# Five matmuls per weight tile in place of six: tokens in parts of 384 and 192

### What does this kernel compute?

```python
D_MODEL = 2048; SEQ = 512; DEC_BATCH = 8; DEC_SEQ = 8; D_FF = 4 * D_MODEL

def decoder_layer(x, ...):
    h = rmsnorm(x, g_mix_pre)
    rq, rk, rv, rg, dq, dk, dv = mixer_projections(h, w_in, pos)      # h @ w_in, 7168 columns
    ...
    x = x + rmsnorm(mix @ w_out, g_mix_post)
    x = x + rmsnorm(cross_attn(rmsnorm(x, g_mem_pre), mem_k, mem_v, w_mem_q, w_mem_o), g_mem_post)
    x = x + rmsnorm(sq_relu_mlp(rmsnorm(x, g_mlp_pre), w_up, w_down), g_mlp_post)
    return x, ret_sT, dk, dv

def sq_relu_mlp(h, w_up, w_down):
    return jnp.square(jax.nn.relu(h @ w_up)) @ w_down
```

### What does the change do?

The tokens are parted at 384 (TA) and 192 (TB) instead of at 288. High and low activations become two planes of one tensor. For a weight tile, the 384-token part has its three matmuls into the first bank. The 192-token part has one matmul of 2 x 192 columns with the weight's high part, whose moving side reads both planes and whose results lie side by side in the second bank, and one of 192 columns with the weight's low part, added to the first 192. Each eviction adds the two halves of the second bank. VectorE reads one PSUM operand at a time here: it copies the low half to SBUF, adds the high half, and then scales; the scale was part of the eviction before. All weight tiles but those of the memory keys and values and of the down projection go through these functions.

```diff
+TA = 3 * P
+TB = T - TA
...
-        act_lo = sb("act_lo", [P, KC, T], F32R)
+        act = sb("act", [P, 2, KC, T], F32R)
+        act_hi, act_lo = act[:, 0], act[:, 1]
...
+            def fold_copy(y, bank):
+
+                V.tensor_copy(y, bank[:, TB:2 * TB]).then_inc(b_low, 1)
+
+            def fold_add(y, bank, before):
+
+                dve.wait_ge(b_low, before + 1)
+                return V.tensor_tensor(y, y, bank[:, 0:TB], ALU.add)
...
+            def z_scaled(n, b):
+
+                y = z_out[b][:, TA:T]
+                fold_copy(y, G[2 * b + 1])
+                fold_add(y, G[2 * b + 1], n + B_IN).then_inc(b_sum, 1)
+                dve.wait_ge(b_sum, n + 1)
+                return V.tensor_tensor(y, y, rstd_b[:, TA:T], ALU.mult)
+
             def z_take(n, b, stored):
 
                 dve.wait_ge(s_tile, n + (G_IN + EXTRA + 1))
                 if stored is not None:
                     dve.wait_ge(s_zst[b], stored)
-                for half in range(2):
-                    cols = slice(half * TH, (half + 1) * TH)
-                    ins = V.tensor_tensor(z_out[b][:, cols], G[2 * b + half][:, 0:TH], rstd_b[:, cols], ALU.mult)
+                z_scaled(n, b)
+                ins = V.tensor_tensor(z_out[b][:, 0:TA], G[2 * b][:, 0:TA], rstd_b[:, 0:TA], ALU.mult)
                 ins.then_inc(s_evac, 1)
...
-                    for half in range(2):
-                        cols = slice(half * TH, (half + 1) * TH)
-                        ins = V.scalar_tensor_tensor(out=u_t[:, cols], in0=(G if b else bank)[2 * b + half][:, 0:TH], scalar=0.0,
-                                                     in1=rstd_b[:, cols], op0=ALU.max, op1=ALU.mult)
-                    ins.then_inc(s_evac, 1)
+                    both, y = (G if b else bank)[2 * b:2 * b + 2], u_t[:, TA:T]
+                    fold_copy(y, both[1])
+                    V.scalar_tensor_tensor(out=u_t[:, 0:TA], in0=both[0][:, 0:TA], scalar=0.0,
+                                           in1=rstd_b[:, 0:TA], op0=ALU.max, op1=ALU.mult)
+                    fold_add(y, both[1], f * FC + 2 * i + (b + B_MLP)).then_inc(b_sum, 1)
+                    dve.wait_ge(b_sum, f * FC + 2 * i + (b + B2_MLP + 1))
+                    V.scalar_tensor_tensor(out=y, in0=y, scalar=0.0, in1=rstd_b[:, TA:T], op0=ALU.max,
+                                           op1=ALU.mult).then_inc(s_evac, 1)
...
-            def parts(b, k, cols, x_hi, x_lo, out, first, last):
-
-                for n, (w, x) in enumerate(((w_hi, x_hi), (w_hi, x_lo), (w_lo, x_hi))):
-                    for half in range(2):
-                        ins = M(out[half][:, 0:TH], w[b][:, cols], x[:, k, half * TH:(half + 1) * TH],
-                                start=first and n == 0, stop=last and n == 2)
-                return ins
...
+            def parts(b, k, cols, x, out, first, last):
+
+                hi, lo, bank, both = w_hi[b][:, cols], w_lo[b][:, cols], out[0][:, 0:TA], out[1][:, 0:2 * TB]
+                M(bank, hi, x[:, 0, k, 0:TA], start=first, stop=False)
+                M(bank, hi, x[:, 1, k, 0:TA], start=False, stop=False)
+                M(both.rearrange("p (a t) -> p a t", a=2), hi, x[:, :, k, TA:T], start=first, stop=False, skip_group_check=True)
+                M(bank, lo, x[:, 0, k, 0:TA], start=False, stop=last)
+                return M(both[:, 0:TB], lo, x[:, 0, k, TA:T], start=False, stop=last, skip_group_check=True)
```

More of the change, by code:

```diff
@@ L71 @@
 G_MLP = G_MO + KC
+B_IN = 0
+B_OUT = B_IN + ZT
+B_FIN = B_OUT + KC
+B_MQ = B_FIN + KC
+B_MO = B_MQ + MH
+B_MLP = B_MO + KC
+B2_MQ = ZT
+B2_MLP = B2_MQ + MH
 DJ = 4
@@ L203, in program @@
         c_vc1 = sb("c_vc1", [P, DB, MC, P], F32, alias)
-        alias.close()
-        act_hi = sb("act_hi", [P, KC, T], F32R)
-        alias = ExitStack()
+        sb("act_hi_rest", [P, KC * T - MH * T - 3 * DB * MC * P], F32, alias)
         sb("act_lo_hold", [P, MH, T], F32, alias)
@@ L214, in program @@
         alias = ExitStack()
+        sb("act_hi_hold2", [P, KC, T], F32, alias)
         g_row = sb("g_row", [P, D], F32, alias)
         alias.close()
-        act_lo = sb("act_lo", [P, KC, T], F32R)
+        act = sb("act", [P, 2, KC, T], F32R)
+        act_hi, act_lo = act[:, 0], act[:, 1]
         z_out = [sb(f"z_out{b}", [P, T]) for b in range(2)]
@@ L248, in program @@
         r_u = sb("r_u", [P, T], F32, both)
+        r_b = sb("r_b", [P, TB], F32, both)
         st = ExitStack()
@@ L497, in program @@
         u_h = sem("u_h")
+        b_low = sem("b_low")
+        b_sum = sem("b_sum")
         u_l = sem("u_l")
@@ L1064, in y_square_last @@
                 for half in range(2):
-                    cols = slice(half * TH, (half + 1) * TH)
+                    cols = slice(TA, T) if half else slice(0, TA)
                     if half:
@@ L1363, in z_ret @@
                 dve.wait_ge(R_ROT.sem, R_ROT.before("u", k))
-                for half in range(2):
[L1365 to L1370, removed]
+                bank, cols = G[2 * b], slice(0, TA)
+                y, rest = r_b[:], slice(TA, T)
+                fold_copy(y, G[2 * b + 1])
+                V.tensor_tensor(r_t[:, cols], bank[:, cols], rcs[:, 0, cols], ALU.mult)
+                fold_add(y, G[2 * b + 1], n + B_IN).then_inc(b_sum, 1)
+                V.tensor_tensor(r_u[0:64, cols], bank[64:128, cols], rcs[64:128, 1, cols], ALU.mult)
+                V.tensor_tensor(r_u[64:128, cols], bank[0:64, cols], rcs[0:64, 1, cols], ALU.mult)
+                dve.wait_ge(b_sum, n + 1)
+                V.tensor_tensor(r_u[0:64, rest], r_b[64:128, :], rcs[64:128, 1, rest], ALU.mult)
+                V.tensor_tensor(r_u[64:128, rest], r_b[0:64, :], rcs[0:64, 1, rest], ALU.mult)
+                R_ROT.did(V.tensor_tensor(r_t[:, rest], y, rcs[:, 0, rest], ALU.mult), "u")
                 dve.wait_ge(R_ROT.sem, R_ROT.of("u", k))
@@ L1546, in part_take @@
                 dve.wait_ge(s_zst[n % 2], 16 * (ZT // 2 + n // 2))
-                for half in range(2):
-                    cols = slice(half * TH, (half + 1) * TH)
-                    ins = V.tensor_copy(z_out[n % 2][:, cols], G[2 * (n % 2) + half][:, 0:TH])
-                ins.then_inc(s_evac, 1)
+                y, bank = z_out[n % 2][:, TA:T], G[2 * (n % 2) + 1]
+                fold_copy(y, bank)
+                V.tensor_copy(z_out[n % 2][:, 0:TA], G[2 * (n % 2)][:, 0:TA])
+                fold_add(y, bank, n + B_OUT).then_inc(s_evac, 1)
             def r_head(h):
@@ L1675, in y_tiles @@
                             dve.wait_ge(s_tile, j + (tile0 + EXTRA + 1))
[L1676 to L1681, removed]
+                            y = yT[:, j, TA:T]
+                            fold_copy(y, bank[1])
+                            ins = V.tensor_copy(yT[:, j, 0:TA], bank[0][:, 0:TA])
+                            if j == KC - 1:
+                                ins.then_inc(n_ev, 1)
+                            fold_add(y, bank[1], j + B_MO).then_inc(s_evac, 1)
                             if 1 <= j < KC - 1:
@@ L1760, in _ @@
                     dve.wait_ge(s_ypart[n // 2 % 4], 16 * (n // 8 + 1))
[L1761 to L1766, removed]
+                y, z, bank = yT[:, n, 0:TA], yT[:, n, TA:T], G[2 * (n % 2) + 1]
+                V.tensor_tensor(z, z, bank[:, TB:2 * TB], ALU.add).then_inc(b_low, 1)
+                ins = V.tensor_tensor(y, y, G[2 * (n % 2)][:, 0:TA], ALU.add)
+                if n == KC - 1:
+                    ins.then_inc(n_ev, 1)
+                fold_add(z, bank, n + B_FIN).then_inc(s_evac, 1)
                 if n < KC - 1:
@@ L1776, in _ @@
                 dve.wait_ge(s_tile, G_MQ + EXTRA + j + 1)
[L1777 to L1780, removed]
+                y, bank = c_q[:, j, TA:T], q_bank[j][1]
+                fold_copy(y, bank)
+                V.tensor_tensor(c_q[:, j, 0:TA], q_bank[j][0][:, 0:TA], rstd_b[:, 0:TA], ALU.mult)
+                fold_add(y, bank, j + B_MQ).then_inc(b_sum, 1)
+                dve.wait_ge(b_sum, j + B2_MQ + 1)
+                V.tensor_tensor(y, y, rstd_b[:, TA:T], ALU.mult).then_inc(s_evac, 1)
                 if j == 1:
@@ L2017, in _, with part_a, part_b, tile @@
             M = nc.tensor.matmul
-            def parts(b, k, cols, x_hi, x_lo, out, first, last):
-                for n, (w, x) in enumerate(((w_hi, x_hi), (w_hi, x_lo), (w_lo, x_hi))):
-                    for half in range(2):
-                        ins = M(out[half][:, 0:TH], w[b][:, cols], x[:, k, half * TH:(half + 1) * TH],
-                                start=first and n == 0, stop=last and n == 2)
-                return ins
-            def tile(b, width, m, ks, x_hi, x_lo, par, before=None):
+            def part_a(b, k, cols, x, bank, first, last):
+                M(bank[:, 0:TA], w_hi[b][:, cols], x[:, 0, k, 0:TA], start=first, stop=False)
+                M(bank[:, 0:TA], w_hi[b][:, cols], x[:, 1, k, 0:TA], start=False, stop=False)
```

(44 more changed lines are left out.)

### Where does the old version spend its time?

One profiled execution on the slowest core, in us unless ns is written; L12 is line 12 of the kernel. 1 busy time (PEld: TensorE's weight loads), 2 busy tenths in 40 slices (PEclk: granted clock), 3 DMA queues, 4 the chain that ended last, 5 costly groups with the idle time before them and its releaser, 6 DMA issues.

```text
span 3048.8 us, 48281 instructions
## 1 busy us (share of the span) xinstructions
PE 2988.0 (98%) x19986; PEld 2735.4 (90%) x19986; DVE 1300.3 (43%) x1876; ACT 788.7 (26%) x954; POOL 160.5 (5%) x270
## 2 busy tenths in 40 slices
PE   7999999999999999999999999999999999999998
PEld 7899999899899998788989889899898898998977
DVE  5544255455565646566333333333323233233235
ACT  6311123322332333434212112122121121221222
POOL 0000002312312010000000000000000000000000
PEclk9999999999999999999999999999999999999999
DMA  5533535545757452523222222222222222322232
GB/s 186 160 106 106 151 113 167 172 134 172 224 173 240 155 204 79 153 74 118 92 79 73 93 73 83 86 79 83 83 82 83 83 83 83 83 83 83 83 147 88
DMA packets 366679, 357.25 MB, mean 117 GB/s; under 512 B 9702, under 2 KB 296668, under 8 KB 364412
## 3 DMA queue, kind: packets, MB, share of 16 engines
q1 hardware_dynamic: 344696, 269.18, 29.1%
q0 software_dynamic: 21664, 86.75, 8.4%
q10 hardware_dynamic: 228, 0.06, 0.0%
HBM read 307.72 MB, written 48.23 MB: 117 GB/s over the span
## 4 chain that ended last, share of the span: by engine, by line
PE 90%; issue 3%; DVE 3%; DMA 1%; POOL 1%; ACT 1%; DVEq 0%; POOLq 0%; ACTq 0%
PE gemm L2023 55%; PE aux L2630 7%; PE aux L2631 7%; PE aux L2632 7%; PE gemm L2635 2%; PE gemm L2634 2%; PE aux L2132 1%; PE gemm L2109 1%; PE aux L2023 1%; DMA d_vp<-in_cache_diff_v 1%; PE aux L2172 1%; PE aux L2188 1%; DVE act_lo L1276 1%; DMA g_row<-in_norm_mlp_post 1%; PE gemm L2052 0%
## 5 line engine op out<-in xcount | busy, mean ns | idle before, releaser
L2023 PE MATMUL gemm<-act_hi,w_hi 128*128 128x288 f32 x4496 | 982.1, 300 | 3.5 <-DVE act_lo L1724 2.7
L2023 PE MATMUL gemm<-act_hi,w_lo 128*128 128x288 f32 x4496 | 963.2, 296 | 0.0
L2023 PE MATMUL gemm<-act_lo,w_hi 128*128 128x288 f32 x4496 | 963.2, 296 | 0.0
L2023 PEld LDWEIGHTS gemm<-act_hi,w_hi 128*128 128x128 f32 x4496 | 723.0, 189 | 34.4 <-issue 23.2
L2023 PEld LDWEIGHTS gemm<-act_hi,w_lo 128*128 128x128 f32 x4496 | 725.0, 189 | 0.0
L2023 PEld LDWEIGHTS gemm<-act_lo,w_hi 128*128 128x128 f32 x4496 | 724.9, 189 | 0.0
L1259 DVE TENSOR_TENSOR w_lo<-w_raw,w_hi 128x2048 fp32r<-128x2048 f32 x214 | 490.0, 2290 | 467.7 <-ACT w_hi L1204 325.9
L2630 PE MATMUL aux<-w_hi,u_hi 128*128 128x512 f32 x1024 | 399.7, 390 | 6.3 <-DVE w_lo L1259 6.3
L2632 PE MATMUL aux<-w_lo,u_hi 128*128 128x512 f32 x1024 | 398.9, 390 | 0.0
L2631 PE MATMUL aux<-w_hi,u_lo 128*128 128x512 f32 x1024 | 398.9, 390 | 0.0
L1204 ACT ACTIVATE w_hi<-w_raw 128x2048 fp32r<-128x2048 f32 x63 | 120.6, 1914 | 539.5 <-PE aux L2632 539.5
(11 more groups left out here) (345 smaller groups left out, 2084.8 us busy)
## 6 DMA issues: line engine op xcount, KB each, us to landing
w_raw<-in_w_mlp_up SPq DMA_DIRECT2D x64, 1024.0 KB, 6.5
w_raw<-in_w_mlp_down SPq DMA_DIRECT2D x64, 1024.0 KB, 5.1
w_raw<-in_w_in SPq DMA_DIRECT2D x56, 1024.0 KB, 5.8
w_raw<-in_w_out SPq DMA_DIRECT2D x16, 1024.0 KB, 6.4
z_scratch<-z_out SPq DMA_DIRECT2D x56, 288.0 KB, 2.1
r_zin<-z_scratch POOLq DMA_DIRECT2D x8, 1152.0 KB, 6.2
d_z<-z_scratch POOLq DMA_DIRECT2D x12, 576.0 KB, 7.7
xin<-in_x_prompt POOLq DMA_DIRECT2D x6, 1024.0 KB, 7.7
```

Source lines behind the costliest of these rows:

```text
L2023: ins = M(out[half][:, 0:TH], w[b][:, cols], x[:, k, half * TH:(half + 1) * TH], start=first and n == 0, stop=last and n == 2)
```

### How fast was the old version?

| | before |
|---|---|
| time, median of 3 runs | 3051.52 us (3050.09 to 3051.59) |
| span of the profiled execution | 3048.8 us, 48281 instructions |
| TensorE matmul busy | 2988.0 us (98%), 19986 matmuls |
| TensorE weight load busy | 2735.4 us (90%) |
| VectorE busy | 1300.3 us (43%) |
| ScalarE busy | 788.7 us (26%) |
| chain that ended last | PE 90%, of it 55% of the span on line 2023 |
| granted TensorE clock, 40 slices | 9 tenths or more in each |

### Faster or slower?

New time over old: 1.0084, so slower.

The changed kernel takes 3075.16 us (median of 4 runs, 3074.96 to 3076.59) against 3050.81 us for the kernel before, measured beside it: a ratio of 1.0084, 95% interval 1.0072 to 1.0096. It is 24.35 us slower; 3,554 us was predicted.

A forecast was written before the change was run, and what follows sets the result against it. TensorE, 98% busy, was taken as the bound: a tile goes from 797 to 1,015 ns (323 for the 192-column matmul, 692 for four 384-column ones), +218 ns x 2,304 = +502 us, giving 3,554 us, range 3,510 to 3,600.

The forecast's parts named there:

- TensorE bounds the kernel and only its time per tile counts: Wherever the change acts, TensorE was taken as the bound, busy 98% of the span, nearly all on weight tiles' matmuls.
- The sixth matmul's fixed part: Per weight tile, five matmuls in place of six save about 12 ns; times 2,304 tiles, 28 us.
- A 64-column matmul costs 110 ns: Narrow matmuls run at four times 0.42 ns per column; the 192-column one takes 323 ns, a tile 1,015 instead of 797.
- The late start of the second 288-column matmul: Beside two 64-column matmuls in the trace before; taken to show their slowness was not only the records' shape.
- Slower was held likely, at 0.77: Chances given for the whole kernel: slower 0.77, faster 0.2, within 0.2% 0.03.
- the price behind it: Weight tiles: 218 ns more on each of 2,304 tiles, +502 us in all.
- A floor set by the weight load: Alternative for the 192-column matmul: 110 ns as weight-load floor, a tile 802 ns, kernel 3,063 us; no chance of its own.
- The additional evictions cost nothing: Additional evictions fall on VectorE, 43% busy, whose banks alternate; priced at nothing.

### Why the prediction failed

**The main cause, as measured.** The kernel became 24.35 us slower because the new 192-column matmul is shorter than the weight load that runs beside it. TensorE loads the weights of the next matmul during the present one; in these weight tiles, loads of 128 columns begin no less than about 110 ns apart, and 192 columns with the matmul's fixed part are through in 93. The next matmul waits some 20 ns, in nearly all of the 2,304 tiles, which is more than the 13 ns of fixed time that the missing sixth matmul saves. A tile (the work on 128x128 weights) went from 800 to 807 ns, 16 of the 24 us; the additions in the evictions cost about 9. With only the waited-for load halved, from 128 to 64 weight columns, and all moving columns kept, a tile took 788 ns and the kernel 3034.4 us. With the load of another matmul halved, one that runs beside 384 columns, the kernel saved nothing (3096.8 us). The Trainium skill, "TensorE: Matmul & The Clock Gate", section "LDWEIGHTS (loading the stationary operand)", gives a load as the number of weight columns over 1.2 in ns, an estimate of 107 for 128; the 110 ns between load starts agree.

**TensorE bounds the kernel and only its time per tile counts: right for two thirds.** With the addition left out of the evictions, a tile still took 807 ns and the loss was 15.7 us, about 2,304 x 7 ns. The other 9 us are the additions.

**The sixth matmul's fixed part is worth 12 ns a tile, 28 us in all: right.** With the waited-for load halved the five matmuls take 788 ns against 800 for six. The Trainium skill, "TensorE: Matmul & The Clock Gate", section "Back-to-back issue gap", puts the constant of an isolated gap at 2.5 ns over the columns at 2.4 GHz; in the stream here 288 columns take 133 ns and 512 take 227, so 13 ns remain, and the measurement decides.

**A 64-column matmul costs 110 ns, four times the column rate, and 192 columns fall with it, 323 ns: wrong, and it is the step that failed.** The 110 ns were read rightly, but they are a floor and no rate. A 192-column matmul takes about 113 ns with what it makes the next one wait, hardly more than the 64-column one. With six matmuls in parts of 384 and 192, so that three in a tile are short, and no addition, a tile took 860 ns, which is three times 113 and three times 173. The agreement of 110 / 64 with four times 0.42 ns was a coincidence of one width. The trace before spoke against it, though ends of matmuls are modelled there: the first 64-column matmul's record is 0.19 us long, some 0.1 us less than the 296 ns of 288 columns, about 0.47 ns a column and not 1.68. The late start of the second 288-column matmul, taken as proof of slow columns, fits the loads as well: the first one's load begins at 1067.40 and takes some 110 ns, so it works from about 1067.51, not from its listed start of 1067.43, and the second follows 133 ns later. Slower was held likely, at 0.77, and the kernel is slower; that was luck, since the price behind it was +502 us and 24 were measured.

**A floor set by the weight load gives a tile of 802 ns and 3,063 us: the right mechanism, priced but left outside the range.** Measured are 807 ns and 3075.16 us. The floor is 113 ns and not 110, the four wide matmuls take 694 ns and not 692, and a tile before took 800 ns and not 797, so a tile loses 7 ns in place of 5; the 9 us of the additions were missing in it.

**The additional evictions cost nothing: wrong by 9 us.** An eviction of the up projection went from two operations of 453 ns to four of 356, 547, 347 and 358 ns. In the long stretches it is hidden: banks alternate, an output of 16 weight tiles takes 13 us, and a tile takes 807 ns with the additions and without. In the retention stage TensorE's order waits for VectorE's other work, and from the first head's end to the eighth's it took 247.1 us with the additions and 243.6 without, 241.5 before; of these 3.5 us, 2.0 go with a fall of the granted clock to half for 3.4 us. The greater part, 6.3 us, comes ahead of that and was not taken apart. A low share of busy time, 43%, said nothing on these stages.

### What carries over to other kernels?

A matmul has two costs that overlap: its moving columns with a small fixed part, and the next weights' load. Before merging or splitting, hold the shortest matmul that results against that load; with the 128-column weight tiles here, whatever falls below about 110 ns is waited out. When a short matmul looks slow, look at the length of its own record and at the weight loads' timeline, and compare a second width, before calling it a rate per column. And price additional evictions by the stage in which that engine is already waited for, not by its share of the span.

### What did the runs show of the hardware that was not expected?

A 192-column matmul of float32r goes through at the rate of 384 columns (251 against 335 ns, 0.44 ns a column); with the waited-for load halved, it and its 384-column successor take 267 ns together, 93 + 173 by the columns. Start times of matmuls can lie ahead of the time at which their weights are there: after the short matmul, the next is listed some 88 ns later and lasts 365 ns in place of 337; the wait is inside its length. Loads of 128 columns differ: beside the 192-column matmul the next load begins 108 ns after that of a weight tile, and 90 ns after that of a transpose; why was not taken apart.

A two-plane moving side of 2 x 192 columns costs no more than 2 ns over a plain one of 384 (175 and 174 ns from start to start in the changed kernel). One of 2 x 256 columns, with the tokens in parts of 320 and 256, stood some 4 ns over the 227 ns of a plain 512-column one; why stays open. So does another cost: with the stationary side of a tile's second matmul cut to 64 columns, whose load was already hidden, a tile rose from 807 to about 819 ns.
